# Two-layer hybrid encoder step, one core: order of the split, scan and product work in the recurrent block, and the place of one norm's squares

## The edit

Three parts. (1) ScalarE makes the high part of c chunks 6 and 7 after two of group 0's gate reads and not ahead of them; VectorE splits the weights of gates group 2 between and after the last chunks' taps, and makes the low parts of c chunks 8 and 9, which GpSimd made. (2) In lru_g group 3 VectorE first makes the low parts of y chunks 0 to 4 and then the second half's addend and three of its scans; before, the addend stood in group 2 and the scans were interleaved with the low parts. (3) The squares for the norm of stage 6 are made by ScalarE into two buffers during lru_o, and GpSimd only adds them.

```diff
--- before.py
+++ after.py
@@ -41,7 +41,9 @@
                 and b * LRU_BLOCK < (m + 1) * P and (b + 1) * LRU_BLOCK > m * P for b in range(LRU_BLOCKS // 2))]
         for m in range(HALF)]
 STAGES = 9
-SQUARES_BEFORE = [0] + [n * (KD - 1) for n in range(STAGES - 1)]
+
+LRU_NORM = 6
+SQUARES_BEFORE = [0] + [(n - (n >= LRU_NORM)) * (KD - 1) for n in range(STAGES - 1)]
 BAND_TILES = sum(map(len, BAND))
 
 
@@ -213,6 +215,7 @@
         up_in = sb("up_in", [P, TOK])
         hidden = [sb(f"hidden{i}", [P, TOK]) for i in range(2)]
         y_now = (*hidden, gate_in, gate_act, up_in)
+        lru_square = (square, last_square)
         mean_w = sb("mean_w", [P, P])
         eps_col = sb("eps_col", [P, 1])
         series = sb("series", [P, 6, KR])
@@ -281,6 +284,7 @@
         pair_free = sem("pair_free")
         x_new, xg_hi_done, xg_done = sem("x_new"), sem("xg_hi_done"), sem("xg_done")
         squared, summed_squares, first_squared = sem("squared"), sem("summed_squares"), sem("first_squared")
+        lru_squared = sem("lru_squared")
         last_squared, first_added = sem("last_squared"), sem("first_added")
         consts, mean_done, std_done, rstd_done = sem("consts"), sem("mean_done"), sem("std_done"), sem("rstd_done")
         gate_in_done, gate_act_done = sem("gate_in_done"), sem("gate_act_done")
@@ -462,7 +466,7 @@
             nc.gpsimd.memset(u_ext[:, :, EXT - 1:EXT], 0.0).then_inc(history_zero, 1)
             pool.dma_start(u_ext[:, :, SAMPLE:SAMPLE + HALO], a["conv_state"]).then_inc(state_landed, 16)
 
-            with pool.Fori(0, KR) as m:
+            with pool.Fori(0, KR - len(U_OF[-1])) as m:
                 pool.wait_ge(c_hi_done, m + 1)
                 nc.gpsimd.tensor_tensor(c_lo[:, m, :], conv[:, m, :], c_hi[:, m, :].bitcast(F32), ALU.subtract) \
                     .then_inc(c_done, 1)
@@ -485,7 +489,11 @@
 
             pool.wait_ge(tails_done, 4)
             pool.dma_start(a["tails"], tails[:]).then_inc(tails_stored, 16)
-            for stage in range(6, 9):
+            for k in range(1, KD):
+                pool.wait_ge(lru_squared, k)
+                pool.wait_ge(summed_squares, LRU_NORM * KD + k)
+                add_square(lru_square[k % 2][:])
+            for stage in range(LRU_NORM + 1, 9):
                 squares(stage)
             pool.wait_ge(kv_stored, 32)
             pool.wait_ge(tails_stored, 16)
@@ -522,6 +530,16 @@
                     act.wait_ge(x_new, k + ((stage - 1) * KD + 1))
                 nc.scalar.activation(xg_of(stage)[0][:, k, :], x[:, k, :], ACT.Copy, scale=gain[:, stage, one(k)]) \
                     .then_inc(xg_hi_done, 1)
+
+            def lru_square_of(k):
+
+                act.wait_ge(x_new, (LRU_NORM - 1) * KD + k + 1)
+                if k == 0:
+                    act.wait_ge(mean_done, LRU_NORM)
+                    nc.scalar.activation(sum_squares[:], x[:, 0, :], ACT.Square).then_inc(summed_squares, 1)
+                    return
+                act.wait_ge(summed_squares, LRU_NORM * KD + max(k - 1, 1))
+                nc.scalar.activation(lru_square[k % 2][:], x[:, k, :], ACT.Square).then_inc(lru_squared, 1)
 
             def root(stage):
 
@@ -676,7 +694,8 @@
                             nc.scalar.activation(conv[:, m, :], u_ext[:, m, 0:CW], ACT.Identity,
                                                  bias=vec["conv_b"][:, one(m)], scale=vec["conv_w"][:, one(m)]) \
                                 .then_inc(conv_first, 1)
-                        conv_high(n - 1)
+                        if n < phase.groups - 1:
+                            conv_high(n - 1)
                     elif kind == "gates":
                         half, is_x = n // 2, n % 2
                         ms = slice(half * HALF, (half + 1) * HALF)
@@ -684,6 +703,8 @@
                             act.wait_ge(gated_used, 1)
                         for m in range(HALF):
                             q = n * HALF + m
+                            if n == 0 and m == 2:
+                                conv_high(len(U_GROUPS) - 2)
                             if m < HALF - 1:
                                 act.wait_ge(gate_summed, n * (HALF - 1) + m + 1)
                             else:
@@ -732,6 +753,8 @@
                         if last:
                             part(nxt, 0)
                         part(nxt, 1)
+                        for m in o_chunks(n):
+                            lru_square_of(m)
 
                 def part(nxt, which):
                     if nxt is not None:
@@ -931,6 +954,12 @@
                     nc.vector.scalar_tensor_tensor(out=conv[:, m, :], in0=u_ext[:, m, tap:tap + CW],
                                                    scalar=vec["conv_w"][:, one(tap * KR + m)], in1=conv[:, m, :],
                                                    op0=ALU.mult, op1=ALU.add).then_inc(conv_step, 1)
+
+            def c_low(m):
+                dve.wait_ge(c_hi_done, m + 1)
+                dve.wait_ge(c_done, m)
+                nc.vector.tensor_tensor(c_lo[:, m, :], conv[:, m, :], c_hi[:, m, :].bitcast(F32), ALU.subtract) \
+                    .then_inc(c_done, 1)
 
             def y_low(m):
                 dve.wait_ge(y_hi_done, m + 1)
@@ -1103,17 +1132,13 @@
                             part(nxt, 1)
                             if n == 0:
                                 b_square(1)
-                            elif n == 2:
+                            elif n == 3:
+                                for m in range(HALF):
+                                    y_low(m)
                                 addend(1)
-                            elif n == 3:
                                 scan(HALF)
-                                y_low(0)
-                                y_low(1)
                                 scan(HALF + 1)
-                                y_low(2)
                                 scan(HALF + 2)
-                                y_low(3)
-                                y_low(4)
                             elif n == 4:
                                 scan(KR - 1)
                                 y_low(HALF)
@@ -1132,14 +1157,20 @@
                         half, is_x = n // 2, n % 2
                         ms = slice(half * HALF, (half + 1) * HALF)
                         if n == 0:
-                            for tap in range(1, CONV_W):
-                                taps(len(U_GROUPS) - 1, tap)
+                            taps(len(U_GROUPS) - 1, 1)
+                            taps(len(U_GROUPS) - 1, 2)
+                            part(nxt, 0)
+                            taps(len(U_GROUPS) - 1, 3)
+                            part(nxt, 1)
+                            for m in U_OF[-1]:
+                                c_low(m)
                             nc.vector.tensor_copy(tails[:, :, 0:HALO], u_ext[:, :, SEQ:SEQ + HALO]) \
                                 .then_inc(conv_tail, 1)
                             nc.vector.tensor_copy(tails[:, :, HALO:2 * HALO], u_ext[:, :, SAMPLE + DEC:EXT - 1]) \
                                 .then_inc(conv_tail, 1)
-                        part(nxt, 0)
-                        part(nxt, 1)
+                        else:
+                            part(nxt, 0)
+                            part(nxt, 1)
                         dve.wait_ge(gate_read, (n + 1) * HALF)
                         if is_x:
                             nc.vector.tensor_tensor(conv[:, ms, :], gated[:], conv[:, ms, :], ALU.mult) \
```

## What the kernel has to compute

```python
def rmsnorm(x, g):
    y = xf * lax.rsqrt(jnp.mean(xf * xf, axis=-1, keepdims=True) + EPS)
    return y * g

def lru_mixer(xn, h0, conv0, w_in, conv_w, conv_b, w_a, b_a, w_x, b_x, lam, w_o):
    gx = xn @ w_in                               # D_MODEL 1024 -> 2 * D_RNN (1280)
    gate = jax.nn.gelu(gx[..., :D_RNN])
    u = gx[..., D_RNN:]
    ext = jnp.concatenate([conv0, u], axis=1)
    c = conv_b + sum(ext[:, j:j + T] * conv_w[j] for j in range(CONV_W))     # 4 taps
    r = jax.nn.sigmoid(blockwise(c, w_a) + b_a)  # 16 blocks of 80
    gin = jax.nn.sigmoid(blockwise(c, w_x) + b_x)
    log_a = (-LRU_C * jax.nn.softplus(-lam)) * r
    a = jnp.exp(log_a)
    bterm = jnp.sqrt(-jnp.expm1(2.0 * log_a)) * (gin * c)
    bterm = bterm.at[:, 0].add(a[:, 0] * h0)
    _, h = lax.associative_scan(_lin_combine, (a, bterm), axis=1)
    y = (h * gate) @ w_o
    return y, h[:, -1], new_conv
```

## Baseline

| | before |
|---|---|
| time, median of three | 1189.68 us (1189.10 to 1191.43) |
| profiled execution | 1188.56 us, its span 1186.8 us |
| TensorE busy | 1170.9 us, 99% |
| VectorE, ScalarE, GpSimd busy | 67%, 49%, 13% |
| granted TensorE clock | 0.997 |
| 825 to 945 us: TensorE, VectorE, ScalarE busy | 117.11, 107.88, 83.34 of 120 us |

### Profiler output for the unedited kernel

One profiled execution on the slowest core, in us unless ns is written; L12 is line 12 of the kernel. 1 busy time (PEld: TensorE's weight loads), 2 busy tenths in 40 slices (PEclk: granted clock), 3 DMA queues, 4 the chain that ended last, 5 costly groups with the idle time before them and its releaser, 6 DMA issues.

```text
span 1186.8 us, 23338 instructions
## 1 busy us (share of the span) xinstructions
PE 1170.9 (99%) x8992; PEld 1163.1 (98%) x8992; DVE 792.8 (67%) x1175; ACT 583.6 (49%) x862; POOL 155.4 (13%) x190
## 2 busy tenths in 40 slices
PE   9999999999999999999999999999999999999996
PEld 8999999999999999999999999999998999999996
DVE  7666655677778665565886655556989856655566
ACT  6444444466655444434564443435795544443353
POOL 0000011212232000012320000111307300000122
PEclk9999999999999999999999999999999999999998
DMA  6554454843345445344464454445454554444542
GB/s 240 178 177 163 139 165 149 272 141 107 107 162 194 155 172 171 129 162 163 155 213 152 166 177 143 148 165 187 148 165 130 197 179 151 173 155 143 174 147 96
DMA packets 37645, 193.22 MB, mean 163 GB/s; under 512 B 4017, under 2 KB 6209, under 8 KB 26065
## 3 DMA queue, kind: packets, MB, share of 16 engines
q1 hardware_dynamic: 35968, 186.81, 47.0%
q0 software_dynamic: 1040, 4.51, 1.1%
q10 hardware_dynamic: 576, 1.05, 0.3%
HBM read 188.78 MB, written 3.58 MB: 162 GB/s over the span
## 4 chain that ended last, share of the span: by engine, by line
PE 91%; DVE 5%; ACT 2%; DMA 1%; issue 1%; SPq 0%; DVEq 0%; ACTq 0%
PE bank L1189 30%; PE bank L1190 29%; PE bank L1191 29%; DVE w_lo L797 2%; DMA raw<-in_up 1%; PE bank L1222 1%; DVE conv L931 1%; ACT w_hi L518 1%; DVE u_ext L944 0%; DVE xg_lo L806 0%; PE bank L1206 0%; PE bank L1236 0%; PE bank L1238 0%; DVE conv L960 0%; PE bank L1263 0%
## 5 line engine op out<-in xcount | busy, mean ns | idle before, releaser
L518 ACT ACTIVATE w_hi<-raw 128x1024 fp32r<-128x1024 f32 (+2 forms) x410 | 370.5, 927 | 341.5 <-PE bank L1191 327.7
L797 DVE TENSOR_TENSOR w_lo<-raw,w_hi 128x1024 fp32r<-128x1024 f32 (+2 forms) x410 | 449.3, 1114 | 80.5 <-ACT w_hi L518 78.4
L1189 PE MATMUL bank<-xg_hi,w_hi 128*128 128x288 f32 x1536 | 455.8, 297 | 1.3 <-DVE w_lo L828 0.8
L1190 PE MATMUL bank<-xg_lo,w_hi 128*128 128x288 f32 x1536 | 452.9, 295 | 0.0
L1191 PE MATMUL bank<-xg_hi,w_lo 128*128 128x288 f32 x1536 | 450.5, 293 | 0.0
L1189 PEld LDWEIGHTS bank<-xg_hi,w_hi 128*128 128x128 f32 x1536 | 288.1, 188 | 2.7 <-DVE xg_lo L806 1.0
L1191 PEld LDWEIGHTS bank<-xg_hi,w_lo 128*128 128x128 f32 x1536 | 288.6, 188 | 0.0
L1190 PEld LDWEIGHTS bank<-xg_lo,w_hi 128*128 128x128 f32 x1536 | 287.9, 187 | 0.4
L1189 PE MATMUL bank<-h_hi,w_hi 128*128 128x288 f32 x704 | 207.7, 295 | 0.0
L1190 PE MATMUL bank<-h_lo,w_hi 128*128 128x288 f32 x704 | 207.5, 295 | 0.0
L1191 PE MATMUL bank<-h_hi,w_lo 128*128 128x288 f32 x704 | 206.3, 293 | 0.0
(11 more groups left out here) (188 smaller groups left out, 1271.0 us busy)
## 6 DMA issues: line engine op xcount, KB each, us to landing
raw<-in_up SPq DMA_DIRECT2D x85, 1024.0 KB, 4.8
raw<-in_down SPq DMA_DIRECT2D x64, 704.0 KB, 4.1
raw<-in_qkv SPq DMA_DIRECT2D x24, 512.0 KB, 4.6
raw<-in_ple SPq DMA_DIRECT2D x16, 640.0 KB, 3.8
raw<-in_lru_in SPq DMA_DIRECT2D x12, 512.0 KB, 4.7
raw<-in_lru_o SPq DMA_DIRECT2D x8, 640.0 KB, 3.9
raw<-in_wo SPq DMA_DIRECT2D x4, 1024.0 KB, 5.0
raw<-in_lru_g SPq DMA_DIRECT2D x8, 512.0 KB, 4.6
```

What stands on the lines that cost most here:

```text
L518: nc.scalar.activation(w_hi[slot][:, cols], raw[slot][:, cols], ACT.Copy).then_inc(w_hi_done, 1)
L797: nc.vector.tensor_tensor(w_lo[slot][:, cols], raw[slot][:, cols], w_hi[slot][:, cols].bitcast(F32), ALU.subtract).then_inc(w_lo_done, 1)
L1189: nc.tensor.matmul(out, w_hi[slot][:, cols], hi[:, k, 0:width], start=start, stop=False)
L1190: nc.tensor.matmul(out, w_hi[slot][:, cols], lo[:, k, 0:width], start=False, stop=False)
```

## On the chip

Run time stayed within half a per cent, up by 0.15%.

The change makes the kernel slower by 0.15%: 1191.34 us, median of 32 runs (1190.36 to 1192.97), against 1189.54 us for the kernel before in as many runs; ratio 1.0015, 95% interval 1.0010 to 1.0021. That is 1.8 us in the medians. The prediction was 1188.9 us, a little faster than before, with a range of 1186.2 to 1191.4; the time lies just inside the range's upper edge, and the kernel moved the other way.

What follows compares the result with a forecast made beforehand. TensorE, 99% busy, bounds the kernel; only about 3 us of idle time can close. Gates -0.8, waits +0.7 - 0.5 and squares -0.2 sum to -0.8 us: 1188.9 us, range 1186.2 to 1191.4.

Steps and rivals of the forecast that it cites:

- the new wait: At lru_o group 1: TensorE wants its weights two to three us before they start, at 902.2 to 904.2 us.
- the sum: Whole kernel: gates -0.8, waits around y and weights +0.7 - 0.5, squares -0.2, together -0.8 us.
- The exchange of waits: Turn from lru_g to lru_o: most of 1.9 us won at y returns as waiting for weights, -0.3 to +1.7 us.
- the 897 to 899 forecast: VectorE in lru_g: the fifth low part of y ends at 897 to 899 us instead of 901.2, paced by GpSimd.
- the old waits: In the recurrent block: about 0.5 us less, from less contention and the later low parts.
- The gates' gain: Gates group 2: weights' low part no longer behind all last taps; 0.6 us go, 0.8 us with the pipeline's restart.
- the 0.2 us of relief: Squares, off the path: less GpSimd work beside VectorE may save 0.2 us.

## Afterwards

### Why the prediction was wrong

The prediction had the kernel a little faster, 1188.9 us; it became 1.8 us slower, 1191.34 against 1189.54 us.

**The main cause.** The change removes TensorE's short waits for y in the recurrent block and makes one of 4.3 us out of them, for the weights of the output projection's second group, which now stand behind an addend and four scans in VectorE's queue. After that wait TensorE's granted clock is 0.51, its 1.2 GHz level, for about 4.5 us, which costs another 2 us. The slow clock is why the kernel is slower; with the clock held up it is no faster than before either. Two runs show the two halves of this. With the new order of y's low parts, addend and scans alone, in the old kernel, the time was 1191.50 against 1189.13 us, the whole loss. With the wait left as it was but filled with 32 matmuls that do nothing, the time fell from 1191.34 to 1189.27 us, and the granted clock stayed at 1.00. That is level with the kernel before beside it (1189.13 us, ratio 1.0002, interval 0.9993 to 1.0011).

**The step that failed: the price of a wait.** The prediction counted the new wait as time for time and put no price on the clock. The slow clock cost 2.0 us by the distances in the trace (19 matmuls, 0.24 us apart instead of 0.13) and 2.1 us by the run that filled the wait. The forecast of 1188.9 us with these 2 us would be 1191.0 us, close to the 1191.34 us measured, but that closeness is in part luck: the gains that the sum counted for the gates and the squares, 0.8 and 0.2 us, did not show either, and the median of the kernel before may hold slow clocks of its own. The Trainium skill, page "TensorE: Matmul & The Clock Gate", section "What's actually happening", says that the array's clock has two levels, 1.2 and 2.4 GHz, set by how busy the engine has been of late. The traces agree: 0.51 and 1.00, 0.24 and 0.13 us from start to start.

**The exchange of waits was seen, and sized within its range.** The prediction said that the low parts of y would come sooner and the second group's weights later, that most of what is won at y comes back as a wait for weights, and that these weights would start at 902.2 to 904.2 us. They started at 903.94 us; the fifth low part of y ended at 898.2 us, in the 897 to 899 forecast; TensorE resumed 1.4 us later than before, where the sum took 0.7 us, the middle of its -0.3 to +1.7 us. Further on 0.9 us of the old waits fell away, where the sum took 0.5 us. The prediction had TensorE want the weights two to three microseconds before their split starts; it was 3.0 us. The wait was 4.3 us because TensorE goes on only when the first half of the split is done, 1.3 us after it starts. So a wait was foreseen, somewhat too short, and its effect on the clock was not.

**The gates' gain was added where it could not arrive.** The prediction took 0.8 us off the sum for the gates' part. The wait did go, and TensorE came out of the gates 0.6 us earlier in the trace (864.58 against 865.17 us), but it reached the output projection only 0.43 us earlier, and what it then waits for is VectorE's queue, which does not start sooner because TensorE did. With the gates' and the squares' parts alone, the kernel took 1188.87 against 1189.13 us, ratio 0.9998 with an interval of 0.9989 to 1.0007: no gain is shown, and its trace has a fourth wait for y, 0.38 us, that was not there before.

**The squares.** Off the path, as predicted; the 0.2 us of relief did not come: 1191.31 us with the squares back on GpSimd, 1191.34 us with them on ScalarE. VectorE's relief by GpSimd was the prediction's guess. The Trainium skill, page "SBUF — State Buffer", section "Who interferes with whom", says that a VectorE instruction with two SBUF inputs and a GpSimd instruction that reads SBUF contend for a shared port. The traces agree for y: GpSimd's first product took 3.58 us before the change, when VectorE ran two splits and the addend beside it, and 2.62 us after, when the addend was gone:

```profile
889.01 2.62 POOL L485 TENSOR_TENSOR hidden<-u_ext,gate_g 128x256 f32<-128x256 f32 x1 [11.01 <-ACT gate_g L787]
```

Both times it ended 0.6 us behind the last of these VectorE instructions (893.10 against 892.49 us before, 891.63 against 891.02 us after), and the next product of that size before the change took 0.63 us in all. For the squares it made no difference that the time shows.

**Why no order of this work is free.** With the late weights moved ahead of the scans, TensorE ran through the second group and then waited 3.5 us for the third group's weights and 0.5 us for y; the time was 1190.80 us, 1.7 us over the kernel before beside it, where the change alone is 1.8 us over. After the change, from 898 to 911 us, VectorE is busy without a pause, with work that TensorE needs in that order or another. A wait moved along a full queue stays a wait. What is not shown is an order that spreads the waits so that the clock never falls; the old one does so in its profiled run and, by its spread of times and clocks, perhaps not in all. That the old order is the best one is not shown either.

### What to carry to other kernels

When TensorE waits several times for a full queue of another engine, removing the first waits does not shorten the queue; it collects them into one longer wait further on. Price such a wait twice: its length, and what the clock costs behind it, here 2 us behind 4.3 us of waiting. And carry a gain only up to the next wait on another engine's chain: the 0.6 us won in the gates came out as 0.3 us at the end, which the measurement can't tell from nothing.

### What the runs showed of the hardware

- The clock can fall among short waits as well as in a long one. With the old order and the gates' and squares' parts, it fell behind three waits of 0.4, 0.2 and 0.9 us, in a stretch of 5 us with 20 matmuls, and just ahead of a fourth of 0.8 us; the granted clock was 0.50 for the next 5 us and 0.86 for the 5 after them. None of this lay in a long wait, so it cost more than behind the 4.3 us wait: 22 distances of 0.24 us between matmuls instead of 17. The kernel before, with 25 matmuls in the same stretch and waits much alike, kept 1.00 in its profiled run.
- Whether the clock falls, and what it costs, seems to vary from run to run of one kernel, and the time with it; only one run of each kernel has a trace. Of the 32 runs of the changed kernel, the five with a mean clock of 0.993 took 1192.3 us on average and the seven with 0.996 took 1190.7 us. The kernel that kept TensorE busy with idle matmuls had the narrowest times of all, ten of eleven within 0.5 us. The kernels with the unfilled 4.3 us wait spread over 1.9 to 2.6 us.
- Even at the full clock each wait costs a little over its length: the second matmul after one starts 0.24 us behind the first instead of 0.13 us, as at 904.85 and 905.09 us in the filled run, and at 908.65 and 908.89 us behind the 3.5 us wait of the run with the weights moved ahead.
